# Delta rule, inverse by levels: the level mask moves from the coupling matrix (GpSimd) to the product in PSUM (VectorE)

**Profiler page.** The page is one execution under the profiler, slowest core; times in us unless marked ns, Lnnn a source line. Parts: engine busy times, 40 slices in busy tenths (PEclk is TensorE's granted clock), DMA queues, the critical chain, the costliest instruction groups (busy, mean ns, idle before and its releaser), DMA issues.

```text
span 1970.0 us, 21753 instructions
## 1 busy us (share of the span) xinstructions
PE 1710.8 (87%) x8528; PEld 1094.8 (56%) x8528; DVE 641.4 (33%) x1213; ACT 385.9 (20%) x693; POOL 168.9 (9%) x162
## 2 busy tenths in 40 slices
PE   5688888888889979779999979986688998999885
PEld 2466555666588858655555549754543443343333
DVE  2287777778720011142222220272331110110002
ACT  2323333333341100111111111273100000000001
POOL 0134423334200000000000000000000000000000
PEclk9699999999999969979999989897899999999997
DMA  9300111110824414428888854201169989999991
GB/s 395 116 26 28 43 43 36 38 43 11 351 87 150 152 46 144 149 105 351 345 353 360 356 222 150 86 0 46 65 257 422 421 324 423 421 361 388 422 421 66
DMA packets 57038, 404.94 MB, mean 206 GB/s; under 512 B 6479, under 2 KB 7635, under 8 KB 9473
## 3 DMA queue, kind: packets, MB, share of 16 engines
q1 hardware_dynamic: 53312, 381.92, 49.1%
q0 software_dynamic: 3648, 21.92, 3.4%
HBM read 402.71 MB, written 1.10 MB: 205 GB/s over the span
## 4 chain that ended last, share of the span: by engine, by line
PE 69%; DVE 12%; DMA 9%; ACT 5%; issue 4%; DVEq 0%; SPq 0%; POOL 0%; ACTq 0%; POOLq 0%
PE bank L578 68%; DMA ring<-in_moe 7%; ACT arena L1201 3%; DMA ring<-in_dense 2%; DVE arena L1600 1%; ACT L1201 1%; DVE arena L1615 1%; DVE arena L1547 1%; PE bank L970 1%; DMA head_w<-in_head_w 1%; DVE arena L1601 1%; DVE arena L1545 1%; DVE arena L1621 0%; ACT L1256 0%; ACT hc L1201 0%
## 5 line engine op out<-in xcount | busy, mean ns | idle before, releaser
L578 PE MATMUL bank<-ring,arena 128*64 128x512 f32 (+1 forms) x2304 | 557.4, 598 | 37.1 <-DMA ring<-in_moe 35.3
L578 PE MATMUL bank<-arena 128*128 128x128 f32 (+2 forms) x3056 | 457.8, 300 | 57.3 <-DVE arena L1879 12.9
L578 PEld LDWEIGHTS bank<-arena 128*128 128x128 f32 (+1 forms) x3056 | 402.4, 192 | 159.4 <-ACT arena L1201 48.9
L1201 ACT ACTIVATE arena<-bank 128x256 f32<-128x256 f32 (+1 forms) x393 | 176.7, 456 | 1251.8 <-PE bank L578 914.0
L578 PEld LDWEIGHTS bank<-ring,arena 128*64 128x64 f32 (+1 forms) x2304 | 187.6, 142 | 368.4 <-issue 362.8
L578 PE MATMUL bank<-hc,head_w 128*128 128x512 f32 (+1 forms) x384 | 166.7, 545 | 22.4 <-DMA head_w<-in_head_w 21.9
L1901 DVE TENSOR_TENSOR arena<-arena,bank 128x256 f32<-128x256 f32 x52 | 21.9, 421 | 375.0 <-ACT arena L1201 375.0
L578 PE MATMUL bank<-arena,ring 128*128 128x256 f32 x512 | 117.1, 393 | 17.6 <-DVE arena L2049 15.9
L578 PEld LDWEIGHTS bank<-arena,ring 128*128 128x128 f32 x512 | 101.2, 198 | 33.9 <-DVE arena L2049 16.7
L578 PE MATMUL bank<-hc,ring 128*128 128x256 f32 x512 | 110.7, 379 | 0.0
L578 PEld LDWEIGHTS bank<-hc,ring 128*128 128x128 f32 x512 | 97.2, 190 | 13.2
(11 more groups left out here) (244 smaller groups left out, 1070.1 us busy)
## 6 DMA issues: line engine op xcount, KB each, us to landing
ring<-in_moe SPq DMA_DIRECT2D x288, 1024.0 KB, 10.0
ring<-in_dense SPq DMA_DIRECT2D x72, 1024.0 KB, 6.5
head_w<-in_head_w POOLq DMA_DIRECT2D x9, 1536.0 KB, 6.7
arena<-decay_rows POOLq DMA_DIRECT2D x16, 256.0 KB, 4.3
xc<-in_xc SPq DMA_DIRECT2D x1, 2048.0 KB, 8.1
arena<-bias_rows POOLq DMA_DIRECT2D x2, 1024.0 KB, 7.4
mats<-in_square SPq DMA_DIRECT2D x1, 1088.0 KB, 12.0
out_y<-xc SPq DMA_DIRECT2D x1, 1024.0 KB, 4.8
```

Of the source, the lines that this page charges most:

```text
L578: return nc.tensor.matmul(out, lhsT, rhs_, start=start, stop=stop, **kw)
L1201: return nc.scalar.activation(out, in_, func, **kw)
```

**Starting point.**

| what | value |
|---|---|
| time, median of 3 | 1969.05 us (1968.81 to 1969.56) |
| profiled execution: its time, its span | 1971.76 us, 1970.0 us |
| TensorE busy | 1710.8 us (87%) |
| VectorE busy | 641.4 us (33%) |
| ScalarE busy | 385.9 us (20%) |
| GpSimd busy | 168.9 us (9%) |
| one turn of the head loop | 58.4 us (the first picks, L1588, start at 396.08 us and at 454.46 us) |

**Reference program.**

```python
    decay = jnp.exp(jnp.where(incl, G[..., :, None] - G[..., None, :], -jnp.inf))
    kb = k * beta[..., None]
    low = jnp.where(strict, jnp.einsum('bhncd,bhnsd->bhncs', kb, k) * decay, 0.0)
    ...
    T = lax.linalg.triangular_solve(eye + low, jnp.broadcast_to(eye, low.shape), left_side=True, lower=True)
    u = T @ (v * beta[..., None])
    w = T @ (kb * jnp.exp(G)[..., None])
```

**Change tried.** The six products of GpSimd, their semaphore and the two `levels` tiles go. TensorE multiplies by the whole coupling, and the mask `off{k}` is multiplied into Y by VectorE as it reads Y from PSUM (128 x 256 for each level and group); ScalarE's copy of Y goes. VectorE's new instruction for the next level's group 0 stands between its work on group 0 and on group 1 of this level; that for group 1 stands ahead of its work on group 0. GpSimd's other products keep their order, with nothing between them; ScalarE does the next head's two first row copies one behind the other.

```diff
 GpSimd, head()
                 pool.wait_ge(s["coupled"], h + 1)
-                for k in range(1, LEVELS):
-                    if k > 2:
-                        pool.wait_ge(s["y_made"], 12 * h + (2 * (k - 3) + 2))
-                    nc.gpsimd.tensor_tensor(levels[k % 2], coupling, times(M(f"off{k}"), TT), ALU.mult
-                                            ).then_inc(s["level_masked"], 1)
-                    if k == 2:
-                        for d in range(2):
-                            pool.wait_ge(s["qk_scaled"], 2 * h + (d + 1))
...
+                for d in range(2):
+                    pool.wait_ge(s["qk_scaled"], 2 * h + (d + 1))
...
 TensorE, head()
                     for g in range(2):
-                        pe.wait_ge(s["level_masked"], 6 * h + k)
                         pe.wait_ge(s["picked"], 12 * h + (2 * (k - 1) + g + 1))
                         for a in range(2):
-                            ins = mm(bank[g][:, a * P:(a + 1) * P], levels[k % 2][:, 2 * g + a, :], turned_part(picked, g)[:, a, :])
+                            ins = mm(bank[g][:, a * P:(a + 1) * P], coupling[:, 2 * g + a, :], turned_part(picked, g)[:, a, :])
                         ins.then_inc(s["y_made"], 1)
                         fill(1)
-                        pe.wait_ge(s["y_copied"], 12 * h + (2 * (k - 1) + g + 1))
+                        pe.wait_ge(s["y_masked"], 12 * h + (2 * (k - 1) + g + 1))
 ScalarE, head()
-                for k in range(1, LEVELS):
-                    for g in range(2):
-                        act.wait_ge(s["y_made"], 12 * h + (2 * (k - 1) + g + 1))
-                        if k > 1:
-                            act.wait_ge(s["x_made"], 12 * h + (2 * (k - 2) + g + 1))
-                        act_fn(flat(Y_[g]), bank[g][:, 0:2 * P], ACT.Copy).then_inc(s["y_copied"], 1)
-                    if k == 1:
-                        act.wait_ge(s["conved"], 3 * h + 3)
-                        act_fn(conv[2], conv[2], ACT.Silu).then_inc(s["activated"], 1)
-                    if not last and k in (1, 5):
-                        pad_rows(h + 1, 0 if k == 1 else 1)
+                act.wait_ge(s["conved"], 3 * h + 3)
+                act_fn(conv[2], conv[2], ACT.Silu).then_inc(s["activated"], 1)
+                if not last:
+                    pad_rows(h + 1, 0)
+                    pad_rows(h + 1, 1)
 VectorE, head()
+                def mask_y(k, g):
+                    dve.wait_ge(s["y_made"], 12 * h + (2 * (k - 1) + g + 1))
+                    if k > 1:
+                        dve.wait_ge(s["x_made"], 12 * h + (2 * (k - 2) + g + 1))
+                    tt_(Y_[g], bank[g][:, 0:2 * P].rearrange("p (a b) -> p a b", a=2), times(M(f"off{k}"), 2), ALU.mult
+                        ).then_inc(s["y_masked"], 1)
+
+                mask_y(1, 0)
                 for k in range(1, LEVELS):
                     for g in range(2):
+                        if g == 0:
+                            mask_y(k, 1)
+                        elif k < LEVELS - 1:
+                            mask_y(k + 1, 0)
                         dve.wait_ge(s["x_made"], 12 * h + (2 * (k - 1) + g + 1))
```

More of the change, by code:

```diff
@@ L270, in build @@
         coupling = place(11)
-        levels = [place(12), place(13)]
         inverse, picked = area(512 * 14, 8, P), area(512 * 16, 8, P)
@@ L526, in head @@
                 pool.wait_ge(s["coupled"], h + 1)
-                for k in range(1, LEVELS):
-                    if k > 2:
-                        pool.wait_ge(s["y_made"], 12 * h + (2 * (k - 3) + 2))
-                    nc.gpsimd.tensor_tensor(levels[k % 2], coupling, times(M(f"off{k}"), TT), ALU.mult
-                                            ).then_inc(s["level_masked"], 1)
-                    if k == 2:
-                        for d in range(2):
-                            pool.wait_ge(s["qk_scaled"], 2 * h + (d + 1))
[L535 to L544, removed]
+                for d in range(2):
+                    pool.wait_ge(s["qk_scaled"], 2 * h + (d + 1))
+                    nc.gpsimd.tensor_tensor(qk[d], qk[d], times(M("tri_f" if d == 0 else "tri_b"), QT), ALU.mult
+                                            ).then_inc(s["masked"], 1)
+                if not last:
+                    pool.wait_ge(s["decay_read"], h + 1)
+                    load_decay(h + 1)
+                pool.wait_ge(s["normed"], 2 * h + 2)
+                for d in range(2):
+                    pool.wait_ge(s["exp_rows_made"], 2 * h + (d + 1))
+                    nc.gpsimd.tensor_tensor(qd[d], conv[0], exp_rows[d], ALU.mult).then_inc(s["q_decayed"], 1)
                 if not last:
```

**Forecast.** The prediction took VectorE to set the pace in a head's levels, busy 28.55 of 30 us. Added 10.7 us less removed 4.7 us gave 6.0 us a head, 48 us for eight: 2017 us, range 1998 to 2031.

**Effect.** New time over old: 1.0209, so slower.

The changed kernel takes 2011.49 us (median of 4 runs, 2009.56 to 2013.52), the kernel before on the same chip 1969.3 us. The ratio is 1.0209, with a 95% interval of 1.0189 to 1.0229: 42 us slower. The two profiled executions lie 38.2 us apart (1971.76 and 2009.99 us).

A forecast was written before the change was run, and what follows sets the result against it.

The forecast's parts named there:

- The direction: Whole kernel: slower, with chance 0.89, against 0.07 for faster and 0.04 for the same.
- the mechanism: In a head's levels: VectorE, busy 28.55 of 30 us, gets new masks and new waits for TensorE, 10.7 us together.
- The masks: On VectorE in the levels: twelve new instructions of 422 ns each add 5.1 us for each head.
- The waits: VectorE idle until TensorE makes Y: five levels of 0.75 us, 3.7 us, and 1.9 us in level 1, per head.
- GpSimd's disturbance: VectorE slowed beside GpSimd's masks: the change gives back 1.8 us ahead of the levels and 2.9 us inside, per head.
- The 3.9 us: Inside one head's levels: VectorE time lost to GpSimd before the change, of which 2.9 us counted as gained.
- The sum: For each head: 10.7 us added less 4.7 us removed, 6.0 us slower, 48 us for eight heads.
- the stretch behind the loop: Behind the heads: the ring of weights is full while they run, so nothing there hides the delay; no size given.
- a way to the other side: In the levels: waits close, 5.7 us of GpSimd's disturbance vanish against 5.1 us of masks; about 1964 us; faster had 0.07.

**Why the prediction was right.**

The forecast was 2017 us, between 1998 and 2031 us, because VectorE, busy 28.55 of 30 us in a head's levels, was given more work and new waits. Measured were 2011.5 us.

The main cause of the loss is where the new masks stand in VectorE's in-order list, not that they stand there. Each level makes two products on TensorE, Y and then X, for each of two groups of chunks, and VectorE's pick (the masking of the inverse for the next level) feeds the next Y. Each mask of the next level's group 0 comes right behind the pick that its product Y needs, so VectorE idles 0.80 us while work on group 1 lies ready; the first mask of group 1 waits 1.70 us, since TensorE makes its Y only behind X of group 0. With only the place of those masks changed (between levels, each behind the subtraction for group 1; the first of a head ahead of two convolution taps and two products of qk), the kernel took 1967.0 us: 44.5 us less than the change and 0.999 (0.998 to 1.000) of the kernel before, with all twelve masks still on VectorE. Moving only the five masks between levels took 27.7 us off, to 1983.8 us. About 6 us of either gain are TensorE's clock, by the profiled executions.

The direction and the mechanism came out as forecast; the sizes of the terms did so less. Term by term, for one head:

- The masks were priced at 5.1 us, twelve of 422 ns. The instruction behind a mask starts 0.34 us after it, so they take 4.1 us of VectorE's list, and the price was 1.0 us too high. Twelve such products added to the old kernel, without any wait for TensorE, cost 4.9 us a head (2008.4 us), part of it by longer collisions with GpSimd.
- The waits were put at five of 0.75 us and one of 1.9 us, 5.6 us. Measured were 6.3 us: five of 0.80 us, 1.70 us, and 0.41 and 0.19 us ahead of group 1's masks in levels 5 and 6, which had been left out.
- GpSimd's disturbance was to give back 4.7 us: 1.8 us ahead of the levels, and 2.9 us inside them of 3.9 us lost. It gave 5.4 us. Ahead of the levels 6.34 us became 4.38 us, 1.96 us; with GpSimd's masks put back, unread, it was 6.34 us again. Inside, the ten picks became 2.6 us shorter (1062 to 797 ns) and the convolution tap in level 4 went from 1.27 to 0.48 us. The 3.9 us were counted too low: at 0.69 us for a pick alone, the ten picks took 3.7 us more before the change, and the tap 0.8 us more than its 0.48 us. How much of what was gained inside the levels belongs to the missing masks stays open: with them back, a turn grew by 2.7 us in four of seven turns and by 4.1 us or more in three, since most of them then fell beside instructions that read PSUM.
- Not counted at all was 0.7 us in which VectorE had waited for TensorE ahead of the subtractions; with the masks in between, that idle time is gone.
- The sum was 6.0 us a head. An undisturbed turn grew by 4.4 us: 4.1 and 6.3 less 5.4 and 0.7 make 4.3 us.
- Not foreseen was TensorE's clock. Behind the levels, 36 matmuls took 5.91 us instead of 4.28 us in three turns (granted clock 0.72 instead of 1.00) and 7.04 us in the last head, 7.7 us in the profiled execution. Why it fell in these turns, and not in others with the same wait of 1.8 us ahead of them, the traces do not tell.

So the sum was about 13 us too high over eight heads, and the clock, which was not in it, added 7.7 us: that the forecast came within 6 us of the measured time is partly luck. Eight times 4.4 us and the clock's share make 43 us, near the 42 us between the medians. The profiled executions lie 38 us apart, as the first and the last head together lost 2.4 us less than that and the stretch behind the loop, which the forecast took to hide nothing, was 2.3 us shorter.

The prediction also named a way to the other side, that the waits close and GpSimd's relief outweighs the masks, at about 1964 us. The kernel with the masks moved came near it, 1967.0 us, though the waits did not close of themselves: it took another order, and 2.1 us of them stayed in a head.

That GpSimd slows VectorE is told by the trace in pairs: a pick, which reads two SBUF tensors, takes 0.69 us alone and 1.58 us beside GpSimd's mask, while a subtraction that reads PSUM keeps 0.68 us beside it. The Trainium skill, SBUF — State Buffer, section "Who interferes with whom", says the same of a VectorE instruction with two SBUF inputs against a GpSimd instruction that reads SBUF; this trace agrees (1.58 against 0.69 us).

**What to carry to other kernels.**

When work moves to an in-order engine, its place in the list can matter more than its length: ask of each new instruction what it waits for, and what that was released by. If the answer is the instruction just ahead of it on the same engine, the whole round trip (here 0.80 us) is lost, unless an independent instruction is put between. An engine's busy time can fall (here from 641.4 to 632.6 us) while the kernel gets slower; read the idle column of the new instruction's group.

**What had not been expected of the hardware.**

- In the old kernel with twelve more products on VectorE, a pick that began at 362.72 us, while GpSimd was issuing DMAs (362.41 to 363.52 us), was not done when GpSimd's next product started at 363.55 us, and ended at 366.06 us, after 3.34 us against 0.69 us alone. Six heads of that execution show it (3.33 to 3.35 us). One VectorE instruction can lie under several GpSimd instructions in a row. The DMA issue by itself need not hold it: in the first head the pick at the same place, 0.31 us behind the start of the same two issues, took 0.69 us. What makes the difference stays open.
- VectorE's instructions follow each other faster than their durations say: a mask of 0.42 us is followed by the next start after 0.34 us, where no wait is between.
